# Gathering tokens for two experts at a time from fp32r halves, with half-tile norms and discarded matmuls, in a two-layer encoder

## What was changed

1. Experts: `xn` is split into fp32r halves `xn_hi`, `xn_lo` once. The loop body holds four experts; the gather serves two experts (256 columns of `sel`), in four pieces within chunks 2 to 5 of each odd expert, into three slots `xg_hi`, `xg_lo`. The combine weight is applied in VectorE's sum (`comb`), but for every fourth expert, whose output is still scaled by `cslot`. At the end the running sum is added in PSUM by a product with the identity.
2. Norms: squares, gains and updates work on 512 columns each instead of 1024; the 1/1024 goes into the scale of the squares; the mixer's first halves run ahead of its last unit.
3. `keep_awake`: TensorE runs bf16 matmuls whose result is discarded, ahead of the norms' transposes, in the router and before the first gather.

```diff
+            def keep_awake(b, count):
+                for _ in range(count):
+                    pe.matmul(bank(b), identb[:, :], maskb[:, 0, :], start=True, stop=True, skip_group_check=True)
+
             def pre_norm(i, m):
                 n = 3 * i + m
+                if m == 0 and i:
+                    pe.wait_ge(pl_sig, 4 * i - 3)
+                    keep_awake(0, 27)
+                if m == 1:
+                    keep_awake(0, 8)
+                if m == 2:
+                    pe.wait_ge(post_gain, 4 * (n - 1) + 1)
+                    keep_awake(0, 3 if i == 0 else 6)
...
             def p_turn(i):
+                keep_awake(0, 9)
...
             def route():
+                keep_awake(0, 9)
                 pe.wait_ge(r_step, R_DIFF)
...
-            def gather(it):
-                pe.wait_ge(e_sel, (it + 1) * 2)
-                for k in range(KT):
+            def gather(pair, j):
+                if j == 0:
+                    pe.wait_ge(e_sel, (pair + 1) * 4)
+                if j >= 2:
+                    pe.wait_ge(e_xlo, pair * 4 + (j - 1))
+                for a in range(2):
+                    k = 2 * j + a
+                    o = bank(2 + j % 2)[:, S * a:S * a + S]
                     for t in range(NT):
-                        ins = pe.matmul(ps[:, 1024 + P * k:1024 + P * k + P],
-                                        xn[:, DM * t + P * k:DM * t + P * k + P], sel[:, P * t:P * t + P],
-                                        start=(t == 0), stop=(t == NT - 1))
-                for t in range(NT):
-                    pe.transpose(bank(7)[:, P * t:P * t + P], sel[:, P * t:P * t + P], ident)
-                for t in range(NT):
-                    ins = pe.matmul(bank(7)[:, 256:257], sel[:, P * t:P * t + P], rk[:, 2 + t:3 + t],
+                        for part in (xn_hi, xn_lo):
+                            ins = pe.matmul(o, part[:, DM * t + P * k:DM * t + P * k + P], sel[:, t, :],
+                                            start=(a == 0 and t == 0 and part is xn_hi),
+                                            stop=(t == NT - 1 and part is xn_lo), skip_group_check=True)
+                if j == 3:
+                    for a in range(2):
+                        for t in range(NT):
+                            ins = pe.transpose(bank(7)[:, S * a + P * t:S * a + P * t + P],
+                                               sel[:, t, P * a:P * a + P].bitcast(F32), ident)
+                ins.then_inc(e_gath, 1)
+
+            def weigh(quad):
+                for t in range(NT):
+                    ins = pe.matmul(bank(6)[:, 0:1], sel[:, t, P:2 * P].bitcast(F32), rk[:, 5 + 2 * t:6 + 2 * t],
                                     start=(t == 0), stop=(t == NT - 1))
-                ins.then_inc(e_gath, 1)
+                ins.then_inc(e_weigh_pe, 1)
...
# TensorE, in the body of each expert
+                        if e % 2 and 2 <= c < 6:
+                            if c == 2:
+                                pe.wait_ge(e_acc, it * 2 + 3)
+                            gather(quad * 2 + (e + 1) // 2, c - 2)
...
-                        pe.wait_ge(e_slots, it + 1)
-                        pe.wait_ge(e_acc, it * 2 + 3)
-                        gather(it + 1)
                         pe.wait_ge(e_tlo, it * NEC + NEC)
...
# VectorE
-            def gathered(it):
-                dve.wait_ge(e_xhi, it + 1)
-                dve.tensor_tensor(br_lo[:, 1, :], ps[:, 1024:2048], br_hi[:, 1, :].bitcast(F32), ALU.subtract)\
+            def gathered(pair, b, j):
+                dve.wait_ge(e_xhi, pair * 4 + (j + 1))
+                dve.tensor_tensor(pair_slots(xg_lo, b, 2 * j), gather_bank(j), pair_slots(xg_hi, b, 2 * j).bitcast(F32),
+                                  ALU.subtract).then_inc(e_xlo, 1)
...
-                dve.tensor_tensor(a, a, bank(b, 1024), ALU.add).then_inc(e_acc, 1)
+                if e == 0:
+                    dve.tensor_tensor(a, a, bank(2, 1024), ALU.add).then_inc(e_acc, 1)
+                else:
+                    c = 2 * t + (e - 1) % 2
+                    dve.wait_ge(e_comb, held)
+                    dve.scalar_tensor_tensor(out=a, in0=bank(2, 1024), scalar=comb[:, c:c + 1], in1=a,
+                                             op0=ALU.mult, op1=ALU.add).then_inc(e_acc, 1)
...
+            def post_by_tile(n, ys):
+                post_start(n)
+                gain(n, ys, 0, 0, 1)
+                y_variance(n, 0, 2)
+                gain(n, ys, 0, 1, 2)
+                update(n, 0, 0, 1)
+                update(n, 0, 1, 2)
+                gain(n, ys, 1, 0, 3)
+                y_variance(n, 1, 4)
+                gain(n, ys, 1, 1, 4)
+                update(n, 1, 0, 3)
+                x_variance(n + 1, 0)
+                update(n, 1, 1, 4)
...
# TensorE, after the last expert
+            def last_scatter(sweeps):
+                pe.wait_ge(e_xlo, sweeps * (2 * NE) + 4)
+                pe.wait_ge(e_acc, sweeps * (NE * 2) + 1)
+                for t in range(NT):
+                    for j in range(2):
+                        pe.matmul(y_experts(t, j), ident, half(yacc, t, j), start=True, stop=False,
+                                  skip_group_check=True)
...
```

More of the change, by code:

```diff
@@ L106, in build @@
         small = sb("small", [P, 96])
-        arena = sb("arena", [P, 20 * 1024])
+        rk = sb("rk", [P, 8])
+        comb = sb("comb", [P, 4])
+        cslot = sb("cslot", [P, 1])
+        nsw_i = sb("nsw_i", [P, 1], I32)
+        hS = sb("hS", [P, NH * HD])[:, :]
+        with nc.sbuf_tensor("arena", [P, 20 * 1024], F32) as arena:
+            pass
+        sb("arena_below", [P, 8 * 1024])
+        moe = sb("moe", [P, 10 * 1024], F32R)
+        sb("arena_above", [P, 2 * 1024])
         ident = cst[:, C_ID:C_ID + P]
@@ L136, in build @@
         utmp = area(15)
+        x_flat = x.rearrange("p t d -> p (t d)")
         xn = arena[:, 0:2048]
         gained = arena[:, 1024 * 14:1024 * 16]
-        junk = area(17)
+        junk = [arena[:, 1024 * a + 512 * j:1024 * a + 512 * j + 512] for a in (17, 19) for j in range(2)]
         gb = area(18)
@@ L258, in h_turned, with half, y_mixer, y_dense @@
             return ps[:, b + S * k:b + S * k + S]
[L260 to L277, removed]
+        def half(ap, t, j):
+            return ap[:, DM * t + 512 * j:DM * t + 512 * j + 512]
+        def y_mixer(t, j):
+            return half(ps[:, 2048:4096], t, j)
+        def y_dense(t, j):
+            return half(ps[:, 0:2048], t, j)
+        def y_experts(t, j):
+            return half(ps[:, 1024:3072], t, j)
+        def y_ple(t, j):
+            return half(eprod, t, j)
+        def pair_slots(xg, b, k0):
+            return xg[:, 0:b + 1:b, k0:k0 + 2, :].rearrange("p e k s -> p k e s")
+        def gather_bank(j):
+            return bank(2 + j % 2).rearrange("p (k e s) -> p k e s", k=2, e=2)
         def unit_w(w, k):
@@ L449, in split, with x_square @@
                     act.activation(w_hi[:, k % NSPL, cols], raw[:, k % RING, cols], ACT.Copy).then_inc(hi_ready, 1)
+            def x_square(n, t, j):
+                if n:
+                    act.wait_ge(x_ready, 4 * (n - 1) + 2 * t + j + 1)
+                else:
+                    act.wait_ge(x_loaded[t], 32)
+                act.wait_ge(post_ssq, 4 * n)
+                act.activation(junk[2 * t + j], half(x_flat, t, j), ACT.Square, scale=DM ** -0.5,
+                               accum_out=small[:, 2 * t + j:2 * t + j + 1]).then_inc(ssq, 1)
             def pre_norm(i, m):
-                n = 3 * i + m
                 for t in range(NT):
[L454 to L462, removed]
+                    for j in range(2):
+                        x_square(3 * i + m, t, j)
                 if m:
@@ L479, in pre_norm_hi, with y_square, post_mixer_early, post_mixer @@
                        .then_inc(hT_hi_ready, 1)
-            def post_norm(n, ys, ready=None):
-                for t in range(NT):
[L484 to L489, removed]
+            def y_square(n, ys, t, j):
+                act.wait_ge(ssq, 4 * (n + 1))
+                act.activation(junk[2 * t + j], ys(t, j), ACT.Square, scale=DM ** -0.5,
+                               accum_out=small[:, 4 + 2 * t + j:5 + 2 * t + j]).then_inc(post_ssq, 1)
+            def post_mixer_early(i):
+                unit_done(act, 0, U_L0 * i + U_MIX - 2)
+                for t in range(NT):
+                    y_square(3 * i, y_mixer, t, 0)
+            def post_mixer(i):
+                act.wait_ge(y0_done, Y_BEFORE[3 * i] + 1)
+                y_square(3 * i, y_mixer, 0, 1)
+                unit_done(act, 0, U_L0 * i + U_MIX - 1)
+                y_square(3 * i, y_mixer, 1, 1)
+            def post_dense(k):
+                for t in range(NT):
+                    for j in range(2):
+                        if (t, j) == (1, 1):
+                            unit_done(act, 0, k)
+                        else:
```

(242 more changed lines are left out.)

267 lines of the change are left out of this document (116 added, 151 removed).

## The program it belongs to

```python
D_MODEL, SEQ, DEPTH, N_EXPERTS, TOP_K, D_FF_EXPERT = 1024, 256, 2, 8, 2, 3584

def swiglu(h, wg, wu, wd):
    return (jax.nn.silu(h @ wg) * (h @ wu)) @ wd

def moe_swiglu(h, router, wg, wu, wd):
    top_val, top_idx = lax.top_k(h @ router, TOP_K)
    combine = jnp.einsum('bsk,bske->bse', softmax(top_val), one_hot(top_idx, N_EXPERTS))
    out = 0
    for e in range(N_EXPERTS):
        out = out + combine[..., e:e + 1] * swiglu(h, wg[e], wu[e], wd[e])
    return out

for i in range(DEPTH):
    h = rms_norm(x, g_mix_pre[i])
    ...                                # three mixers, gated and merged: y
    x = x + rms_norm(y, g_mix_post[i])
    h = rms_norm(x, g_ffn_pre[i])
    y = swiglu(h, ...) if i == 0 else moe_swiglu(h, ...)
    x = x + rms_norm(y, g_ffn_post[i])
    gate = sigmoid(rms_norm(x, ple_g_in[i]) @ ple_w_gate[i])
    x = x + rms_norm((p[i] @ ple_w_proj[i]) * gate, ple_g_post[i])
```

## Where the time went without the edit

| | before |
|---|---|
| time, median of 3 runs (lowest to highest) | 2075.19 us (2074.61 to 2076.75) |
| profiled execution: its time, span | 2073.83 us, 2072.0 us |
| granted TensorE clock, mean of the span | 0.987 |
| PE busy | 2002.7 us (97%) |
| DVE busy | 1562.3 us (75%) |
| ACT busy | 1340.0 us (65%) |
| DMA | 524.93 MB, mean 253 GB/s |

### Profiler output for the unedited kernel

The page is one execution under the profiler, slowest core; times in us unless marked ns, Lnnn a source line. Parts: engine busy times, 40 slices in busy tenths (PEclk is TensorE's granted clock), DMA queues, the critical chain, the costliest instruction groups (busy, mean ns, idle before and its releaser), DMA issues.

```text
span 2072.0 us, 31587 instructions
## 1 busy us (share of the span) xinstructions
PE 2002.7 (97%) x11899; PEld 1778.4 (86%) x11899; DVE 1562.3 (75%) x1643; ACT 1340.0 (65%) x1435; POOL 28.0 (1%) x40
## 2 busy tenths in 40 slices
PE   7999999899989999999699999999999999999996
PEld 7999999899969999999688888888888888888885
DVE  5658656654564677656699898989989899898985
ACT  5745454443455655455488787878878788787873
POOL 0000000000000000000100000000000000000000
PEclk9999999999999999999799999999999999999998
DMA  8545435555554545435399999999999999999991
GB/s 290 178 147 188 148 123 179 173 182 194 172 172 143 183 148 182 141 124 198 101 361 371 330 371 340 368 365 340 371 331 370 340 366 377 329 371 330 376 328 31
DMA packets 264482, 524.93 MB, mean 253 GB/s; under 512 B 9940, under 2 KB 12756, under 8 KB 264404
## 3 DMA queue, kind: packets, MB, share of 16 engines
q1 hardware_dynamic: 260948, 518.02, 71.3%
q10 hardware_dynamic: 3456, 5.80, 1.0%
HBM read 521.16 MB, written 1.05 MB: 252 GB/s over the span
## 4 chain that ended last, share of the span: by engine, by line
PE 77%; DVE 3%; ACT 1%; POOL 1%; issue 0%; DVEq 0%; ACTq 0%
PE ps L1369 24%; PE ps L1371 23%; PE ps L1370 23%; PE ps L1726 2%; PE ps L1768 1%; DVE x L832 1%; POOL small L1334 0%; DVE hT_lo L792 0%; PE ps L1743 0%; PE ps L1744 0%; DVE arena L784 0%; PE ps L1520 0%; PE ps L1543 0%; PE ps L1460 0%; DVE w_lo L774 0%
## 5 line engine op out<-in xcount | busy, mean ns | idle before, releaser
L774 DVE TENSOR_TENSOR w_lo<-raw,w_hi 128x1024 fp32r<-128x1024 f32 x982 | 1174.4, 1222 | 308.9 <-ACT w_hi L449 265.1
L449 ACT ACTIVATE w_hi<-raw 128x1024 fp32r<-128x1024 f32 x982 | 1023.8, 1059 | 312.0 <-PE ps L1371 303.3
L1369 PE MATMUL ps<-w_hi,br_hi 128*128 128x512 f32 x1512 | 594.5, 393 | 3.9 <-DVE br_lo L1229 2.5
L1371 PE MATMUL ps<-w_hi,br_lo 128*128 128x512 f32 x1512 | 589.9, 390 | 0.0
L1370 PE MATMUL ps<-w_lo,br_hi 128*128 128x512 f32 x1512 | 588.5, 389 | 0.0
L1369 PE MATMUL ps<-hT_hi,w_hi 128*128 128x256 f32 x1632 | 466.2, 286 | 9.3 <-DVE hT_lo L792 5.1
L1371 PE MATMUL ps<-hT_hi,w_lo 128*128 128x256 f32 x1632 | 462.4, 283 | 0.0
L1370 PE MATMUL ps<-hT_lo,w_hi 128*128 128x256 f32 x1632 | 462.4, 283 | 0.0
L1369 PEld LDWEIGHTS ps<-w_hi,br_hi 128*128 128x128 f32 x1512 | 283.9, 188 | 61.9 <-issue 2.6
L1371 PEld LDWEIGHTS ps<-w_hi,br_lo 128*128 128x128 f32 x1512 | 283.7, 188 | 60.2
L1370 PEld LDWEIGHTS ps<-w_lo,br_hi 128*128 128x128 f32 x1512 | 284.1, 188 | 57.2
(11 more groups left out here) (230 smaller groups left out, 1366.4 us busy)
## 6 DMA issues: line engine op xcount, KB each, us to landing
raw<-in_moe_w_gate_dram SPq DMA_DIRECT2D x112, 1024.0 KB, 6.9
raw<-in_moe_w_up_dram SPq DMA_DIRECT2D x112, 1024.0 KB, 7.0
raw<-in_moe_w_down_dram SPq DMA_DIRECT2D x112, 1024.0 KB, 7.0
raw<-in_w_in_dram SPq DMA_DIRECT2D x92, 1024.0 KB, 5.1
raw<-in_w_branch_dram SPq DMA_DIRECT2D x12, 1024.0 KB, 5.1
raw<-in_dense_w_gate_dram SPq DMA_DIRECT2D x11, 1024.0 KB, 5.2
raw<-in_dense_w_up_dram SPq DMA_DIRECT2D x11, 1024.0 KB, 5.3
raw<-in_dense_w_down_dram SPq DMA_DIRECT2D x11, 1024.0 KB, 5.1
```

Of the source, the lines that this page charges most:

```text
L449: act.activation(w_hi[:, k % NSPL, cols], raw[:, k % RING, cols], ACT.Copy).then_inc(hi_ready, 1)
L774: dve.tensor_tensor(w_lo[:, k % NSPL, cols], raw[:, k % RING, cols], w_hi[:, k % NSPL, cols].bitcast(F32), ALU.subtract).then_inc(lo_ready, 1)
L1369: pe.matmul(o, l_hi, r_hi_, start=start, stop=False, skip_group_check=True)
L1371: return pe.matmul(o, l_lo, r_hi_, start=False, stop=True, skip_group_check=True)
```

## Forecast, written ahead of the run

TensorE was taken to set the time in the experts' stage, busy all 120 us of an expert. Savings of 13 + 1.5 + 4 + 9 + 10 = 37.5 us, less some 3, gave 2041 us, 8 times in 10 between 2028 and 2056.

## On the chip

The edit cost 1.3% of the run time.

The changed kernel takes 2101.45 us (median of 4, 2100.21 to 2104.94) against 2075.14 us for the kernel before (median of 4): a ratio of 1.0129, 95% interval 1.0113 to 1.0145. It is slower by 26 us, where 34 us less were forecast, and the time lies outside the stated range.

The account below looks back on a forecast made before the run.

Parts of the forecast that it names:

- What leaves TensorE's queue there leaves the time: Experts' stage: TensorE sets the time, so work removed from its queue shortens the kernel, as long as DMA keeps up.
- The clock: Discarded matmuls raise TensorE's clock: losses of 3 us after the dense stage, 4 around the router; with other norms 9 regained.
- The price of a gather: Experts: 32 fp32r matmuls of 122 ns shared by two experts, 3.9 us a pair instead of 7.1.
- 13 + 1.5 us: Experts: four gather pairs give 13 us; combine weights kept for every fourth expert only give 1.5 us more.
- The norms and their clock: Half-tile norms: 1.7 us for each of six, 10 us; clock regained by discarded matmuls, with the other norms: 9 us.
- the first gather: Ahead of the experts: 9 us from its start to the first matmul becomes some 5 in four pieces, saving 4 us.
- The strongest way to the other side: Evictions or DMA at no more than 356 GB/s stall each expert 5 us: experts lose 40 us, kernel about 2080 us.
- the 3 us that my sum took back: New waits between gather pieces and their evictions, on a VectorE 93% busy, take back some 3 us of the saving.

## Afterwards

### Why the prediction was wrong

**"What leaves TensorE's queue there leaves the time": this step failed.** TensorE had been busy for all 120 us of an expert, and I took each of its instructions for a cost of its own. The 3.57 us gather was also a cover. It stood between the transposes of the last hidden chunk and the product that needs ScalarE's and VectorE's conversion of that chunk. With the gather moved into the middle, TensorE waits 2.65 us for VectorE at the end of each of the eight experts, 21.2 us in all. The main cause of the slower kernel is this place: the kernel before with its gather moved alone, from behind the last transposes to chunk 5, took 2103.91 us instead of 2073.69 us, 30 us more, which is more than the 26 us that the whole change lost. With half the new gather put back at four of the eight ends the changed kernel took 2087.9 us instead of 2101.45 us, and the wait at these ends was 0.38 us.

**The clock: I counted it only where it could be gained.** With discarded matmuls and half-tile norms the granted clock rose, from 0.58 to 0.77 behind the dense stage and from 0.69 to 0.88 around the router; which of the two did it was not tried. But the new waits made seven spells of 3.4 us at half the clock inside the experts, a loss of 12 us. With 12 discarded matmuls put into each wait they were gone and the time was 2090.35 us, 11 us less.

**The price of a gather was right.** I forecast 3.9 us for two experts and 13 + 1.5 us saved; the pieces take 3.8 us, and with transposes and weights 16 us went.

**That the other products stay as they are was a silent step, and wrong.** 2688 of the 4032 expert matmuls now read their stationary operand from the new slots and start every 233.4 ns instead of 227.4, 16 us in all. With the slots, and the arena they follow, moved by 704 bytes in each partition the spacing was 227.4 ns and the kernel took 2083.68 us, 17.8 us less than the change.

**The norms and their clock were sized too high, the first gather nearly right.** I counted 10 us for shorter norms, 9 for the clock and 4 for the first gather, 23 in sum. The experts start 9.0 us earlier, and behind them 1.4 us are gained: 10.4 us. From the first gather's first matmul to the first product of the experts it was 9.0 us (1018.86 to 1027.87) and is 5.5 us (1013.31 to 1018.84): 3.5 of the 4 us. That leaves 6.9 us for norms and clock, where I took 19. TensorE's pause between products ahead of the dense stage went from 10.09 to 9.28 us, the one behind it from 5.59 to 5.10, the one ahead of the second mixer from 13.05 to 10.77: 0.8, 0.5 and 2.3 us, where I took 1.7 us for each norm. How the 6.9 us divide between clock and halves was not tried.

**The strongest way to the other side had the size and the wrong waits.** I named a stall of 5 us in each expert from the new evictions or from DMA, and 2080 us. The stall is 2.65 us, with 1.7 us more for the clock behind seven of the eight, but it comes from neither: DMA moved 344 GB/s after against 354 before with its queue waiting for a free ring slot as before, and TensorE waits nowhere between the pieces. So the 3 us that my sum took back for waits between pieces and evictions were in the wrong place too.

One loss of 4.2 us is new and not explained in full. Where the loop body of four experts comes round, ScalarE is idle for 4.8 us with nothing in the profile that it waits for, then loads a table twice, and TensorE stands for 1.3 and 2.9 us. The kernel before came round seven times with 0.3 us of such idle time in all, though it loaded tables twice each time. All five kernels traced with the body of four experts have this idle time once, of 3.7 to 4.9 us, and none of the three with the body of one expert has more than 0.3 us. The Trainium skill, page "ScalarE: Activation LUTs", section "What ACT_TABLE_LOAD costs", gives about 1283 ns for a load; the traces agree, with 1.28 us. So the loads are not what is new; the idle time is found only with the longer body, and what fills it stays open.

### What to carry to other kernels

Before moving work off a busy engine's critical spot, read what the next instruction on that engine waits for and since when: an instruction that ends just as another engine's result comes in is a cover, and a row of waits that stands at zero may be zero because of it. Put back at least as much work as the covered conversion takes, or fill the wait with discarded matmuls to save the clock. When a matmul's operand moves to another tile, compare the spacing of the starts before and after; the two cures tried here, 11 us for the clock and 16 us for the spacing, would together bring the changed kernel to some 2074 us by an estimate, the time of the kernel before; this was not run.

### What the runs showed of the hardware

The spacing of fp32r matmuls of 512 columns with a 128 x 128 stationary operand depended on where the slot of that operand starts in its partition. With the moving tile's buffer at 128 bytes past a multiple of 1024, a slot at 448 past gave 233.4 ns, at 512 past 232.8 ns, at 128 past 227.4 ns; a move of another slot by 81,920 bytes, a multiple of 1024, left 227.3 ns. Inside a slot the eight stationary tiles of 512 bytes start 448 and 960 past in turn, and both kinds had 233.3 ns, so the phase counts within 512 bytes at most; and as starts at multiples of 128 bytes were both fast and slow, the grain is coarser than 128. The padding moved the whole arena along, but in the same trace only the matmuls with a gathered half were slow. Whether it is the phase itself or its distance to the moving tile's was not tried. In a long stream this is 2.6%, and it is read best from the starts: the mean durations are 395 to 399 ns in the slow case and 390 to 395 in the fast one.

A wait of 2.65 us on TensorE, in a stage that was otherwise busy for 100 us and more, was in seven of eight cases followed by 3.4 us at the granted clock of 0.5, the level of 1.2 GHz, beginning between 0.4 us before and 1.3 us after the wait's end. With the operand moved by 704 bytes it was so in four of eight, and in the kernel before with its gather moved alone in five of eight, once for 6.8 us. Twelve discarded matmuls of 2.75 us in its place kept the clock at 2.4 GHz.
